# Filling the attention steps of a three-layer kernel with the products of its projections

**Profiler page.** The page is one execution under the profiler, slowest core; times in us unless marked ns, Lnnn a source line. Parts: engine busy times, 40 slices in busy tenths (PEclk is TensorE's granted clock), DMA queues, the critical chain, the costliest instruction groups (busy, mean ns, idle before and its releaser), DMA issues.

```text
span 2287.5 us, 28298 instructions
## 1 busy us (share of the span) xinstructions
PE 2231.9 (98%) x10138; PEld 1811.3 (79%) x10138; DVE 856.5 (37%) x1286; ACT 814.8 (36%) x1095; POOL 1012.7 (44%) x846
## 2 busy tenths in 40 slices
PE   8999999999999999999988999999998999999997
PEld 6777878888888888888767888888886778888885
DVE  6434667533441111231166533322224445332212
ACT  4235665422232322231244343332223534333321
POOL 5431245645554445554511454445544125444452
PEclk9999999999999999999999999999999999999998
DMA  5222122322222222232220222223232112322222
GB/s 182 76 75 72 40 92 74 113 107 93 93 92 101 101 92 86 91 117 92 101 60 23 74 92 97 105 75 101 100 119 93 28 49 95 106 92 92 86 97 75
DMA packets 33279, 202.83 MB, mean 89 GB/s; under 512 B 3964, under 2 KB 4220, under 8 KB 14780
## 3 DMA queue, kind: packets, MB, share of 16 engines
q1 hardware_dynamic: 30508, 192.94, 24.4%
q0 software_dynamic: 2704, 8.97, 1.4%
HBM read 199.74 MB, written 2.15 MB: 88 GB/s over the span
## 4 chain that ended last, share of the span: by engine, by line
PE 94%; DVE 4%; ACT 1%; issue 1%; DMA 0%; DVEq 0%; SPq 0%; ACTq 0%; PEldq 0%
PE bank L313 27%; PE bank L315 27%; PE bank L314 27%; PE bank L511 3%; PE bank L488 2%; PE bank L498 1%; PE bank L636 1%; PE bank L624 1%; PE bank L650 1%; DVE pool_a L1723 1%; PE bank L484 1%; DVE temp_b L1533 0%; PE bank L483 0%; PE bank L582 0%; PE bank L536 0%
## 5 line engine op out<-in xcount | busy, mean ns | idle before, releaser
L853 POOL TENSOR_TENSOR w_low<-raw,w_high 128x512 fp32r<-128x512 f32 (+2 forms) x768 | 962.8, 1285 | 1107.2 <-ACT w_high L973 1107.2
L313 PE MATMUL bank<-x_low,w_high 128*128 128x512 f32 x1728 | 676.7, 392 | 10.8 <-DVE x_low L1529 9.6
L315 PE MATMUL bank<-x_high,w_low 128*128 128x512 f32 x1728 | 673.1, 390 | 0.0
L314 PE MATMUL bank<-x_high,w_high 128*128 128x512 f32 x1728 | 673.0, 389 | 0.0
L973 ACT ACTIVATE w_high<-raw 128x2048 fp32r<-128x2048 f32 (+1 forms) x192 | 344.6, 1795 | 649.2 <-PE bank L315 649.2
L313 PEld LDWEIGHTS bank<-x_low,w_high 128*128 128x128 f32 x1728 | 324.8, 188 | 80.9 <-POOL w_low L923 9.6
L314 PEld LDWEIGHTS bank<-x_high,w_high 128*128 128x128 f32 x1728 | 324.9, 188 | 68.5 <-issue 1.4
L315 PEld LDWEIGHTS bank<-x_high,w_low 128*128 128x128 f32 x1728 | 324.8, 188 | 67.9
L313 PE MATMUL bank<-act_low,w_high 128*128 128x512 f32 x528 | 205.4, 389 | 0.0
L314 PE MATMUL bank<-act_high,w_high 128*128 128x512 f32 x528 | 205.4, 389 | 0.0
L315 PE MATMUL bank<-act_high,w_low 128*128 128x512 f32 x528 | 205.4, 389 | 0.0
(11 more groups left out here) (242 smaller groups left out, 2444.8 us busy)
## 6 DMA issues: line engine op xcount, KB each, us to landing
raw<-wmain SPq DMA_DIRECT2D x144, 1024.0 KB, 4.8
raw<-wdown SPq DMA_DIRECT2D x48, 704.0 KB, 4.1
bias<-distance_table POOLq DMA_DIRECT2D x28, 256.0 KB, 3.5
raw<-wmain SPq DMA_DIRECT2D x4, 512.0 KB, 8.7
x_residual<-x SPq DMA_DIRECT2D x4, 512.0 KB, 7.6
out<-qk SPq DMA_DIRECT2D x8, 256.0 KB, 2.2
matrices<-mats SPq DMA_DIRECT2D x1, 512.0 KB, 12.1
r_blocks<-rg POOLq DMA_DIRECT2D x1, 512.0 KB, 6.5
```

Source lines behind the costliest of these rows:

```text
L313: pe.matmul(target, sh, ml, start=start and k == 0, stop=False)
L314: pe.matmul(target, sh, mh, start=False, stop=False)
L315: last = pe.matmul(target, sl, mh, start=False, stop=stop and k == n - 1)
L853: pool.tensor_tensor(wl[:, c, part], raw[:, c, part], wh[:, c, part].bitcast(F32), ALU.subtract).then_inc(low_ready, 1)
```

**Old kernel.**

| what | value |
|---|---|
| time, median of 3 | 2284.95 us |
| the profiled execution's time / its span | 2289.18 / 2287.5 us |
| PE busy | 2231.9 us, 98% |
| PEld busy | 1811.3 us, 79% |
| DVE, ACT, POOL busy | 856.5, 814.8, 1012.7 us |
| the chain that ended last | PE 94%, DVE 4%, ACT 1%, issue 1% |
| granted clock, mean | 0.992 |

**Task.**

```python
# second block ("even"): 8 moba heads (64 wide), 4 differential heads (two 64-wide maps, 128-wide values)
q, k, v, dq, dk, dv = split(rmsnorm(x) @ even_w_in)
o_moba = softmax(q k^T / 8 + bias, causal) v                  # at 512 tokens all past blocks are taken
o_diff = rmsnorm((p0 - lam * p1) dv) * subln * (1 - lam_init) # p0, p1: softmaxes of a head's two maps
x = x + concat(o_moba, o_diff) @ even_w_out
x = x + conv_ffn(x)
# third block ("odd"): 8 dilated heads (64 wide), 4 latent (MLA) heads: 128 wide + 64 wide with rope, 128-wide values
q, k, v, cq, ckv, kr = split(rmsnorm(x) @ odd_w_in)
o_dil = softmax(q k^T / 8 + bias + log(count of the three dilations), causal) v
q_nope, q_rope = rmsnorm(cq) @ w_uq ; k_nope, v_m = rmsnorm(ckv) @ w_ukv
o_mla = softmax((q_nope k_nope^T + rope(q_rope) rope(kr)^T) / sqrt(192), causal) v_m
x = x + concat(o_dil, o_mla) @ odd_w_out
x = x + conv_ffn(x)
return rmsnorm(x) * final_norm
```

**Patch.**

- The loops over attention units are unrolled into one list `UNITS` of 28 units (8 diff, 8 moba; 8 dil, 4 mla). Bank 7 becomes a spare bank, bank 6 alone takes the values.
- Between a unit's steps `fill(g, b)` issues a part of a projection: in units 0 to 8 the moba queries and keys (no longer in `eqk`), in unit 9 the turning of the four diff tiles, in units 10 to 15 the first half of the rows of the output projection, tiles 0 to 5; in the dilated units the rotations and the MLA projections, in unit 24 the turning of the dilated tiles, in 25 to 27 the first half of `oout`.
- The output projections' weights are cut by rows; the rest of the first half, the other turnings and the second half follow the attention.
- The MLA rope queries are staged with zeros in the other 64 rows, so that their product has 128 rows.
- The last tile of the last feed-forward, its sums, its normalisation and the stores are done in two token halves, the factor as a column per token block.

```diff
+UNITS = [(kind, n, u) for kind, pairs in (("diff", 4), ("moba", 4), ("dil", 4), ("mla", 2)) for n in range(pairs)
+         for u in range(2)]
+MOBA, DIL, MLA = 8, 16, 24
@@ TensorE @@
-                    if kind == "mla":
-                        half = slice(64 * u, 64 * u + 64)
-                        pe.matmul(bank[b][:, 0:n], qs[:, u, q], qk[:, i * 2 + (4 + u), 0:n], start=True, stop=False)
-                        last = pe.matmul(bank[b][:, 0:n], tmpa[half, i, q], qk[half, 11, 0:n], ...)
+                if kind == "mla":
+                    pe.matmul(bank[b][:, 0:n], qs[:, u, q], mla_qk[:, 4 + 2 * m + u, 0:n], start=True, stop=False)
+                    last = pe.matmul(bank[b][:, 0:n], gs[:, u, q], qk[:, 11, 0:n], start=False, stop=True)
...
+            def attend(first, end):
+                for b in range(NB):
+                    scores(first, b)
+                fill(first, 0)
+                for g in range(first, end):
                     for b in range(NB):
+                        transposes(g, b)
+                        if g + 1 < end:
+                            scores(g + 1, b)
+                        if (g, b) != (first, 0):
+                            fill(g, b)
+                        if b:
+                            values(g, b - 1)
+                    values(g, NB - 1)
+            def spare(use):
+                if SPARE[use]:
+                    pe.wait_ge(sem("spare_read"), SPARE[use])
+                return bank[7][:, :]
+            def fill(g, b):
+                if g < 7:
+                    moba_product(g, 2 * b)
+                    moba_product(g, 2 * b + 1)
+                elif g < 9:
+                    moba_product(7, 4 * (g - 7) + b)
+                elif g == 9:
+                    target = spare(("eturn", b))
+                    pe.wait_ge(sem("y_token"), b + 1)
+                    turn(target, 4 + b).then_inc(sem("spare_ready"), 1)
+                elif g < DIL:
+                    first_half("eout", g - 10, b)
+                elif g < MLA:
+                    at = 4 * (g - DIL) + b
+                    if at in (0, 5, 6):
+                        rotate((0, 5, 6).index(at))
+                    elif at < 5:
+                        mla_query(4 + (at - 1) // 2, (at - 1) % 2)
+                    elif at < 15:
+                        mla_query((at - 7) // 2, (at - 7) % 2)
+                    elif at < 19:
+                        mla_key(at - 15)
+                    elif at < 23:
+                        mla_value(at - 19)
+                elif g == MLA:
+                    target = spare(("oturn", b))
...
+                else:
+                    t = 2 * (g - MLA - 1) + b // 2
+                    first_half("oout", t, b % 2 * 2)
+                    first_half("oout", t, b % 2 * 2 + 1)
+            def project_out(name, ready, read, units, turned):
+                for h in range(4):
+                    if h == 3:
+                        for t in (6, 7):
...
+                            for k in range(4):
+                                last = out_product(name, 0, t, k, bank[t - 6][:, :])
+                            last.then_inc(sem("spare_ready"), 1)
...
+                    turn(bank[TURN_BANK[h]], first + h).then_inc(sem("turned"), 1)
+                for k in range(4):
+                    pe.wait_ge(sem("turn_read"), turned + k + 1)
+                    for t in range(4):
+                        last = out_product(name, 1, t, k, bank[OUT_BANK[t]][:, :])
...
+                for t in range(4, KT):
+                    for k in range(4):
+                        last = out_product(name, 1, t, k, bank[OUT_BANK[t]][:, :])
+                    last.then_inc(sem(ready), 1)
-            feature_major("eqk", 8, ...)
+            feature_major("eqk", 4, ...)
-            attend(("diff", 4, 0), ("moba", 4, 8))
-            turn(0, 16, "y_token")
-            feature_major("eout", 4, acts(yh, yl), ...)
+            attend(0, DIL)
+            project_out("eout", "eo_ready", "eo_read", DIL, 0)
@@ GpSimd @@
+            for g in range(2, DIL):
+                query(g)
+                if g in (4, 6, 8, 10):
+                    low(0, BASE["mq"] + g // 2, g // 2 % 2)
+                    pool.wait_ge(low_ready, PIECES * (BASE["mq"] + g // 2 + 1))
@@ ScalarE, order of the weights' high parts @@
+            def refilled(g):
+                if g in (2, 4, 6):
+                    spare_refill(("mq", g - 1), g // 2 % 2 ^ 1, BASE["mq"] + 1 + g // 2)
+                elif g == 9:
+                    spare_refill(("mq", 7), 1, BASE["mq"] + 5)
...
@@ TensorE, last tile of the last feed-forward, in two token halves @@
+                half(0, 0, every, stop=False, arrive=(0, chunk0, 3))
+                half(0, 1, every, start=False, arrive=(0, chunk0 + 1, 3)).then_inc(sem(ready), 1)
+                half(1, 0, every, stop=False)
+                sums(0)
+                half(1, 1, slice(0, 4), start=False, stop=False)
+                spread(0)
+                half(1, 1, slice(4, HALF), start=False).then_inc(sem(ready), 1)
+                sums(1)
+                spread(1)
@@ VectorE, its end @@
+                evict(0)
+                invert(0)
+                outputs(0, 0, 5)
+                evict(1)
+                outputs(0, 5, KT)
+                invert(1)
+                outputs(1, 0, KT)
```

More of the change, by code:

```diff
@@ new lines, in column @@
+                def column(i, j):
+                    pe.wait_ge(sem(read), i * 2 + (n * (KT + 2) + j + 1))
+                    for c in range(2):
+                        pe.wait_ge(sem(x_ready), n * FT + (c + 1) * HALF)
+                        products(bank[j][:, :], weights(c, 0, HALF, P), x[c * HALF:(c + 1) * HALF],
+                                 start=c == 0, stop=c == 1, arrive=(i * 4, n0 + 2 * j + c, 3))\
+                            .then_inc(sem(ready), 1)
+                for i in repeat(pe, 4 if n < 2 else 3):
+                    for j in range(2):
+                        column(i, j)
@@ new lines, in down, with last_column, half, sums @@
+                if n == 2:
+                    column(3, 0)
+                    last_column(n0 + 14, x, ready, read)
+            def last_column(chunk0, x, ready, read):
+                def half(h, c, ks, **kw):
+                    w = weights(c, 0, HALF, P)
+                    xs = [(a[:, token_halves[h]], b[:, token_halves[h]]) for a, b in x[c * HALF:(c + 1) * HALF]]
+                    return products(bank[1 + h][:, 0:2 * P], w[ks], xs[ks], **kw)
+                def sums(h):
+                    pe.wait_ge(sem("square_added"), KT * 6 - 1)
+                    pe.wait_ge(sem("x_squared"), KT * 6 + h)
+                    for b in (2 * h, 2 * h + 1):
+                        pe.matmul(bank[3][:, b:b + 1], tmpb[:, 0, b * P:(b + 1) * P], ones[:, 0:1],
+                                  start=True, stop=False)
+                        last = pe.matmul(bank[3][:, b:b + 1], tmpa[:, 1, b * P:(b + 1) * P], ones[:, 0:1],
+                                         start=False, stop=True)
+                    last.then_inc(sem("sums_ready"), 1)
+                def spread(h):
+                    pe.wait_ge(sem("rstd_ready"), 7 + h)
+                    for b in range(2):
+                        factor = last_rstd[:, 2 * h + b:2 * h + b + 1].to_broadcast([P, P])
+                        last = pe.matmul(bank[4 + h][:, b * P:(b + 1) * P], factor, ident, start=True, stop=True)
+                    last.then_inc(sem("last_spread"), 1)
+                every = slice(0, HALF)
+                pe.wait_ge(sem(read), 2 * (KT + 2) + KT)
+                half(0, 0, every, stop=False, arrive=(0, chunk0, 3))
[7 more added lines that the diff above has]
+                spread(1)
@@ new lines, in scores @@
+            def scores(g, b):
+                kind, m, u = UNITS[g]
+                n = (b + 1) * P
+                q = slice(b * P, n)
+                if b == 0:
+                    pe.wait_ge(sem("q_staged"), g + 1)
+                    if kind == "mla":
+                        pe.wait_ge(sem("rope_staged"), g - MLA + 1)
+                if g:
+                    pe.wait_ge(sem("s_read"), 4 * (g - 1) + b + 1)
+                if kind == "mla":
+                    if g == MLA and b == 0:
+                        pe.wait_ge(sem("spare_read"), SPARE["uv", 3] + 1)
+                        pe.wait_ge(sem("roped"), 3)
+                    pe.matmul(bank[b][:, 0:n], qs[:, u, q], mla_qk[:, 4 + 2 * m + u, 0:n], start=True, stop=False)
+                    last = pe.matmul(bank[b][:, 0:n], gs[:, u, q], qk[:, 11, 0:n], start=False, stop=True)
+                else:
+                    k = {"moba": 4, "diff": 12, "dil": 4}[kind] + m
+                    last = pe.matmul(bank[b][:, 0:n], qs[:, u, q], qk[:, k, 0:n], start=True, stop=True)
+                last.then_inc(sem("s_ready"), 1)
@@ new lines, in transposes, with values @@
+            def transposes(g, b):
```

(154 more changed lines are left out.)

532 lines of the change are left out of this document (240 added, 292 removed).

**Predicted.** TensorE's in-order instruction stream, waiting between the attention's chained steps, was taken as the bound. Gains of 18 + 3 + 8 + 3 + 5 + 7 = 44 us, less 7 given back, left about 37: 2248 us, likely 2234 to 2264.

**After the run.** New time over old: 0.9971, so close to no change.

The changed kernel takes 2279.08 us (median of 16 runs, 2276.58 to 2281.81) beside 2284.89 us for the kernel before (16 runs): ratio 0.9971, 95% interval 0.9964 to 0.9978. It is 5.8 us faster; 37 were forecast. The profiled execution took 2279.66 us, its span is 2277.7.

What follows compares the result with a forecast made beforehand.

Steps and rivals of the forecast that it cites:

- That the fillers fit into the old waits: Attention units: products done anyway, and the turning, go into TensorE's waits, adding nearly no work; an unwaiting unit takes 5.5 us.
- That the 64-row rope product is slow: Four MLA units, 37.7 us: 5 us were put down to the short operand, removed by 128 rows with zeros.
- The 18 us of even waits: Sixteen even units: 89 us needed, 108.4 in the window, so about 18 us are waits and lower clock.
- The 7 us given back: Estimated new losses in the changed kernel, 2, 3 and 2 us, taken off the 44 us of gains.
- The three items named: Uncovered first exponentials, 2 us; GpSimd's split ahead of the eleventh query, 3; one spare bank in the dilated units, 2.
- GpSimd's split of a weight chunk ahead of the eleventh query: Even attention: the split of the second output chunk stands in order before that query; 3 us given back.
- Waits for the one spare bank in the dilated units: Short dilated units: the bank's reader must finish before the next filler starts; 2 us given back.
- the first exponentials: Start of both attentions: the first exponentials stay uncovered; 2 us given back.
- a gain from turning there: The turning, 9.3 us for about 6 of work, moves into attention waits; 3 us gained.
- The 7 us at the end: After the last product, 17.5 us: smaller reciprocal, other steps at half width, 1 us more of products; 7 us off.
- The rival, that the fillers make waits of their own: Some 56 uses of one bank, each waited for 1 us, cost 56 against 44: about 2297 us; chance of slower 0.05.

**Why the prediction was wrong.**

The forecast was 2248 us: 44 us of waits and slow steps removed, 7 given back. The changed kernel takes 2279.1 us, 5.8 less than before. The main cause is that the new order of the output projections makes a wait at the start of both feed-forwards which costs most of what the filled attention had gained: with only the second half of these projections computed tile by tile instead of four tiles at once, the kernel takes 2267.3 us, 11.8 less. With the new end alone, and the old attention, it takes 2281.4; so the rest of the change is worth 14.1 us without that wait and 2.3 with it.

**That the fillers fit into the old waits: right where nothing else interferes.** A unit of the even layer with 24 filler products takes 11.0 us, its own 5.5 and 5.5 of products, with no idle TensorE over seven units.

**That the 64-row rope product is slow: right, and more than forecast.** A unit with MLA scores and no filler went from 9.2 to 7.5 us, 1.7 each, about 6.6 for the four units where 5 were forecast. A rope product of 512 columns takes 1.06 us to the start of the next product in the kernel before, 0.86 in the changed one.

**The 18 us of even waits: too high by 4.** The profiled execution of the kernel before took 2289.2 us, 4 above the median; it had a mean granted clock of 0.95 in this stretch and took 108.4 us there. The same instructions took 104.5 at 1.00 in the run that changed the end alone. A clock that one execution loses is not a wait that the change removes.

**The 7 us given back: the step that failed.** The three items named come to about their size. GpSimd's split of a weight chunk ahead of the eleventh query cost the unit before it about 2 us, 3 forecast: this unit took 11.5 us in the changed kernel, 10.9 with the projections tile by tile, and 9.25 with the split moved as well. Waits for the one spare bank in the dilated units, 2 forecast, are eight of 0.26 to 0.52 us in the trace, 2.7 in all. At the first exponentials, 2 forecast, TensorE shows no wait; it is idle 0.95 and 0.84 us ahead of the first scores, for a step of VectorE. What the list put at nothing is larger.

First, the feed-forwards' start, 11.8 us. The second half of the output projection went row block by row block over four tiles, so all four end within about 2 us. VectorE needs about 2.7 us for each tile's residual step and falls behind, and the code lets the feed-forward begin only after the sixth of them. TensorE waited 3.66 and 3.67 us, and then ran at half clock for some 6 us: three products in 1.28 us instead of 0.68. The profile names GpSimd's low part of the next weight chunk as what was waited for, and ScalarE splits that chunk only after the fourth tile. But the piece that was needed was done 3 us earlier, and a run that moved only ScalarE's split forward gained nothing (2281.1 us, with a wait of 4.9 us for the same sixth step). The order of the loops, four tiles inside the loop over row blocks, stands in the change itself, so this could have been asked beforehand. So does a second thing: the count of six fits the old banks, and in the new order the two banks that the feed-forward writes first are free after four steps, 7 us earlier in the trace. Whether a lower count alone would have removed the wait was not run.

Second, a square root in ScalarE's order between the diff and the moba units, about 5 us. It waits for VectorE's variance and needs two table loads of 1.28 us, and the copy that TensorE needs stands behind. Before, the root stood after the attention. Leaving it out took the first moba unit (unit 8, counted from 0) from 13.1 to 8.5 us, and the kernel from 2265.5 to 2260.5 us where the projections went tile by tile and GpSimd's split was moved. The Trainium skill, "ScalarE: Activation LUTs", section "Table sets: the hidden batching unit", advises doing all exponentials and then all square roots, since each change of set is a table load. By that rule the trace agrees: two loads in the middle of the exponentials. The Trainium skill, "ScalarE: Activation LUTs", section "What ACT_TABLE_LOAD costs", has about 1283 ns for the load, as here, and a drain of about 1380 ns more, which this trace does not show: the load that starts at 1185.82 us is followed by the next activation at 1187.11.

Third, the turnings in the second moba unit (unit 9) through the single spare bank, where the forecast had a gain from turning there: 12.9 us with the other waits gone, of which 5.4 are the unit's own work and about 2 the turnings', so 5 to 6 are lost. The turnings beside the first MLA units waited another 2.2 us. Both are read from the traces alone; no run took them apart.

**The 7 us at the end: too high.** The tail shrank from 17.5 to 10.7 us as forecast, but the last tile in halves costs TensorE more: from the last feed-forward's sum of squares to the last product 349.1 us before, 351.3 after, 2 us where 1 was allowed. The end alone, timed by itself, brought 2.9 us (2281.4); why not the 4.6 that the two traces show is open.

Left out are thus 11.8, 5, 5 to 6 and 2.2 us, too high by 4 each the even waits and the end, and too low by 1.6 the rope: about 31 us, the size of the miss. These sizes come from different runs and traces, so the sum is rough.

**The rival, that the fillers make waits of their own:** it was given 2297 us, for some 56 uses of one bank at 1 us each. The mechanism occurs, with the 2.7 us in the dilated units and the 5 to 6 in unit 9, but the larger losses came from orders of work between the engines. With the projections tile by tile, GpSimd's split moved and the square root left out the kernel takes 2260.5 us.

**What to carry to other kernels.**

When work is moved to fill an in-order engine's waits, walk every other engine's order past the same point: what stands ahead of the copy, the query or the freed bank that the filled engine needs next. When the order of banks changes, go through the counts that other stages wait for. An order of loops that ends several output tiles together hands their whole evacuation to the stage behind it; end the tiles one by one at the pace of the engine that empties them. When waits are summed from one trace, check the granted clock of the stretch first. When a profile names what ended a wait, check in the code which piece was needed and when that piece was done.

**What the runs showed of the hardware.**

TensorE's clock has two levels, 1.2 and 2.4 GHz. After 3.66 us without products, at the start of the even feed-forward, the granted clock of the changed kernel was at the lower one for 6 us, and three products took 1.28 us instead of 0.68; so this wait cost about 3 us more, nearly its own length again. It does not follow each time: in the run without the square root TensorE stood 3.68 us at the start of the odd feed-forward, and the clock was 1.00 from there to the sum of squares.

```profile
1290.88:1296.90 6.02, 6.01 (x14) 4.76 (x15) 4.67 (x6) 2.26 (x5) 1.21 (x1) 0.50 0.51 177
```
```profile
1896.04:1907.00 10.96, 10.96 (x48) 9.08 (x49) 6.04 (x8) 6.29 (x8) 3.31 (x3) 1.00 0.27 96
```

The granted clock is the third number from the end of each row.

VectorE slowed while GpSimd formed low parts. In the changed kernel GpSimd works from 1286.22 to 1292.09; of VectorE's steps the multiply and the addition that read two tiles of the memory on chip take 1.27 and 1.74 us instead of 0.75 and 0.68, the addition that reads a bank stays at 0.68. The two longer steps put the next tile's addition off by 1.6 us, of the 3.66 that TensorE waited:

```profile
1284.52 0.68 DVE L1634 TENSOR_TENSOR temp_b<-temp_b,temp_a 128x512 f32<-128x512 f32 x1
1285.12 0.68 DVE L1624 TENSOR_TENSOR x_residual<-x_residual,bank 128x512 f32<-128x512 f32 x1
1286.79 1.27 DVE L1628 SCALAR_TENSOR_TENSOR x_low<-x_residual,columns,x_high 128x512 fp32r<-128x512 f32 x1 [0.99 <-ACT x_high L1125]
1287.98 1.74 DVE L1634 TENSOR_TENSOR temp_b<-temp_b,temp_a 128x512 f32<-128x512 f32 x1
1289.65 0.68 DVE L1624 TENSOR_TENSOR x_residual<-x_residual,bank 128x512 f32<-128x512 f32 x1
```

The Trainium skill, "SBUF — State Buffer", section "🔬 SBUF: two separate sides", says that VectorE and GpSimd share one pair of ports as an exclusive lock and that a VectorE operation with two inputs in that memory takes part in it; the trace agrees, in which operations slow down and which do not.
